# Prompt attention: the copy of the turned queries out of PSUM, shared between ScalarE and VectorE

**Profiler page.** The page is one execution under the profiler, slowest core; times in us unless marked ns, Lnnn a source line. Parts: engine busy times, 40 slices in busy tenths (PEclk is TensorE's granted clock), DMA queues, the critical chain, the costliest instruction groups (busy, mean ns, idle before and its releaser), DMA issues. The chain is left out here.

```text
span 2389.1 us, 39356 instructions
## 1 busy us (share of the span) xinstructions
PE 2298.6 (96%) x13280; PEld 1925.3 (81%) x13280; DVE 1430.4 (60%) x3080; ACT 1081.4 (45%) x2437; POOL 446.6 (19%) x338
## 2 busy tenths in 40 slices
PE   6999999999999899999999999999999999779998
PEld 6987987987987687877788888887998998557775
DVE  4666667667666533433752887741776776586532
ACT  4555456357257423423422433332767787432221
POOL 2054045036036000000320434310000000001100
PEclk9999999999999999999999999999999999979999
DMA  4322421421412643310145223222534365983310
GB/s 124 104 72 68 131 71 60 149 67 56 148 49 95 246 163 119 111 70 3 64 160 175 87 85 105 95 86 86 143 97 125 95 170 135 240 251 105 127 45 23
DMA packets 191792, 263.15 MB, mean 110 GB/s; under 512 B 33959, under 2 KB 127295, under 8 KB 189592
## 3 DMA queue, kind: packets, MB, share of 16 engines
q1 hardware_dynamic: 191640, 261.15, 35.5%
HBM read 195.61 MB, written 69.29 MB: 111 GB/s over the span
## 5 line engine op out<-in xcount | busy, mean ns | idle before, releaser
L870 PE MATMUL bank<-wh,uH 128*128 128x512 f32 x704 | 274.3, 390 | 0.0
L871 PE MATMUL bank<-wl,uH 128*128 128x512 f32 x704 | 274.0, 389 | 0.0
L872 PE MATMUL bank<-wh,uL 128*128 128x512 f32 x704 | 273.9, 389 | 0.0
L1832 ACT ACTIVATE sc<-sc,nmx 128x128 f32<-128x128 f32 (+1 forms) x384 | 169.7, 443 | 83.9 <-DVE nmx L1922 82.0
L2871 PE MATMUL bank<-uH,wxh 128*128 128x364 f32 (+1 forms) x504 | 166.2, 330 | 2.0 <-ACT raw L2490 1.1
L2872 PE MATMUL bank<-uL,wxh 128*128 128x364 f32 (+1 forms) x504 | 165.6, 329 | 0.0
L2873 PE MATMUL bank<-uH,wxl 128*128 128x364 f32 (+1 forms) x504 | 165.6, 329 | 0.0
L2078 PE MATMUL bank<-kT,qT 128*128 128x128 f32 (+1 forms) x768 | 162.3, 334 | 0.5 <-DVE nmx L1922 0.5
L2057 PE MATMUL bank<-vv,pT 128*128 128x64 f32 x1120 | 151.9, 271 | 6.4 <-DVE pT L1902 5.3
L870 PEld LDWEIGHTS bank<-wh,uH 128*128 128x128 f32 x704 | 132.1, 188 | 27.6
L872 PEld LDWEIGHTS bank<-wh,uL 128*128 128x128 f32 x704 | 132.1, 188 | 27.5
(11 more groups left out here) (398 smaller groups left out, 5502.2 us busy)
## 6 DMA issues: line engine op xcount, KB each, us to landing
mix<-scratch_acum SPq DMA_DIRECT2D x32, 512.0 KB, 3.8
yin<-scratch_yT SPq DMA_DIRECT2D x16, 1024.0 KB, 4.8
wr<-in_a_in_w SPq DMA_DIRECT2D x16, 1024.0 KB, 7.6
wx<-in_m_in_w SPq DMA_DIRECT2D x24, 512.0 KB, 3.8
scratch_q<-rot SPq DMA_DIRECT2D x48, 256.0 KB, 2.0
scratch_u<-ub SPq DMA_DIRECT2D x48, 256.0 KB, 3.0
u<-scratch_u SPq DMA_DIRECT2D x24, 512.0 KB, 5.3
qn<-scratch_q SPq DMA_DIRECT2D x46, 256.0 KB, 4.0
```

The costliest lines, as they stand in the source:

```text
L870: pe.matmul(bank[:, t % 3, :], high, whigh, start=(k == 0), stop=False)
L871: pe.matmul(bank[:, t % 3, :], high, wlow, start=False, stop=False)
L872: last = pe.matmul(bank[:, t % 3, :], low, whigh, start=False, stop=(k == KT - 1))
L1832: last = act.activation(v, v, ACT.Exp, bias=nmx[:, sl, head(j, x):head(j, x) + 1], accum_out=mxs[:, sl, AH + head(j, x):AH + head(j, x) + 1])
```

**Timings so far.**

| what | value |
|---|---|
| median of 3 runs | 2388.87 us (2387.53 to 2393.14) |
| the profiled execution, its own time | 2390.9 us |
| its span in the profile | 2389.1 us |
| TensorE matmul busy in the span | 2298.6 us (96%) |
| VectorE busy | 1430.4 us (60%) |
| ScalarE busy | 1081.4 us (45%) |
| prompt attention lies at about | 1664 to 2024 us |
| TensorE weight loads busy, 1910 to 2024 us | 100.59 of 114 us |
| VectorE busy, 1910 to 2024 us | 82.67 of 114 us |
| ScalarE busy, 1910 to 2024 us | 96.36 of 114 us |

**Task.**

```python
DILATION_GROUPS = ((128, 1), (512, 4), (2048, 16))      # window, dilation; 16 heads of 64, 4 key heads

def dilated_attend(q, kv_groups, rows_groups):
    for gi in range(N_DGROUPS):
        ...
        s = jnp.einsum('bqkrd,bqjkd->bqkrj', qg, kg).astype(jnp.float32)
        s = jnp.where(valid[None, :, None, None, :], s, -jnp.inf)
        lse = jax.nn.logsumexp(s, axis=-1)
        pr = jnp.exp(s - lse[..., None])
        o = jnp.einsum('bqkrj,bqjkd->bqkrd', pr.astype(vg.dtype), vg)
        outs.append(o.astype(jnp.float32))
        lses.append(lse)
    wts = jax.nn.softmax(jnp.stack(lses, axis=0), axis=0)
    o = jnp.sum(jnp.stack(outs, axis=0) * wts[..., None], axis=0)
```

**Change tried.** Of each query part of units 1 to 23, ScalarE now copies partitions 0 to 63 alone, and VectorE copies partitions 64 to 127, after it has masked pair 4 (first query part) or pair 6 (second) and copied the turned pair 2 or 4 out. VectorE's copy counts up a semaphore of its own, which an earlier stage has left at 1. TensorE waits for it too before it turns the next part through the same bank, and before the first scores of the next unit.

```diff
@@ take4(act, i, un, part)
             else:
-                for x in range(2):
+                for x in range(1 if un else 2):
                     hs_ = slice(64 * x, 64 * x + 64)
                     last = act.copy(qT[hs_, sl, 4 * (part - 1):4 * part, x, :], bank[hs_, b, :].rearrange("p (h n) -> p h n", h=4))
                 last.then_inc(f4["tr_ready"], 1)
+
+        half_ready, HALF0 = j3["tab_ready"], 1
+
+        def take_half(dve, i, un, part):
+
+            sl, hs_ = un % 2, slice(64, 128)
+            dve.wait_ge(f4["tr_full"], turn_of(i, 6, 3 * un + part + 1))
+            dve.tensor_copy(qT[hs_, sl, 4 * (part - 1):4 * part, 1, :],
+                            bank[hs_, 7, :].rearrange("p (h n) -> p h n", h=4)).then_inc(half_ready, 1)
@@ section4_vector, body
                     if st0 > 1:
                         evacuate(i, st0 - 2, kind if j > 1 else before)
+                    if j in (4, 6) and un < UN - 1:
+                        take_half(dve, i, un + 1, j // 2 - 1)
@@ turn4(pe, i, un, part)
             if un:
                 pe.wait_ge(f4["tr_ready"], turn_of(i, 6, 3 * un + part) if un > 1 or part else 2)
+                if un > 1 or part > 1:
+                    pe.wait_ge(half_ready, turn_of(i, 4, HALF0 + 2 * (un - 1) + max(0, part - 1)))
@@ section4_tensor, body
                 if un:
+                    pe.wait_ge(half_ready, turn_of(i, 4, HALF0 + 2 * un))
                     pe.wait_ge(f4["kp_ready"], turn_of(i, 2, un))
```

**After the run.** New time over old: 1.0045, so close to no change.

The changed kernel took 2402.84 us (median of 4 runs, 2400.35 to 2405.5) beside 2389.23 us before (4 runs, 2387.53 to 2393.14). The medians differ by 13.6 us; the ratio is worked out as 1.0045, about 11 us, with a 95% interval of 1.0027 to 1.0063. The kernel became slower. In the profiled executions the spans are 2400.7 and 2389.1 us. VectorE's busy time grew from 1430.4 to 1463.3 us, ScalarE's fell from 1081.4 to 1052.4.

A forecast was written before the change was run, and what follows sets the result against it. TensorE was taken to set the pace of the prompt attention, stopping for VectorE in one-tile units. 2388.9 + 4 (VectorE's copy) - 1.5 (ScalarE's shorter work) = about 2391 us, 8 in 10 between 2385 and 2398.

The forecast's parts named there:

- TensorE sets the pace: Prompt attention: TensorE hardly stops in two-tile units; in one-tile units 6.0 of 90 us idle ended with VectorE's copy.
- two-tile units have room for VectorE's copy: Two-tile units: 0.50 of the copy's 0.69 us falls into VectorE's wait, 0.2 into its lead over TensorE; cost nothing.
- ScalarE's relief: One-tile units: half of ScalarE's 1.17 us copy per part removed, 46 times; worth about 1 to 2 us over 13 units.
- The forecast's rival: One-tile units: pauses are late exponentials handed on; 0.6 us back in each of 13, 2381 us; faster by over 0.3%: 0.08.
- The step that failed: One-tile units: next mask and copy 0.7 us later, mostly absorbed by TensorE; 0.2 to 0.4 us a unit left, 3 to 5 us.
- The net of the forecast: Whole kernel: plus 4 us for VectorE's copy, minus 1.5 us for ScalarE's shorter work, on 2388.9 us: about 2391 us.

**Why the prediction was wrong.**

**The main cause.** The change made the kernel slower, because in the one-tile units (scores 128 wide) VectorE's copy of half the queries stands between two operations that TensorE's pace depends on. With the copy, VectorE's round from copying one pair's turned probabilities to masking the next pair's scores took 1.18 us instead of 0.39. The stage was measured by the intervals between ScalarE's copies of the turned keys, one for each unit. The loss that can be placed this way is some 7 us of the 11 that the ratio gives. Over the last twelve intervals, with the added copies of nine one-tile and three two-tile units, the changed kernel lost 6.4 to 6.6 us of some 158. The same copy in the kernel before, with nobody waiting for its result, lost 4.2 us of that; the waits of TensorE for the half, above all before the first scores of a unit, make up the other 2.2 us, which is net of what ScalarE's shorter work gave back. Putting the copy in front of the mask instead of behind it, with the same work on every engine, cut the loss to 1.9 us. The added waits alone, with ScalarE still copying both halves, cost nothing there (157.53 against 157.65 us).

**What bounds the stage.** The forecast said that TensorE sets the pace, that in one-tile units it stops for VectorE and not for ScalarE, and that two-tile units have room for VectorE's copy. That was right where a two-tile unit follows another: six such intervals kept their 110.11 us to 0.01 us. It missed where a one-tile unit follows: four such intervals, outside the disturbed stretch named below, grew by 0.15 to 0.23 us each, 0.7 us together, and by as much with the same copy that nobody waited for.

**ScalarE's relief.** Put at 1 to 2 us. With the upper half of the queries copied by nobody, the last twelve intervals were 0.4 us shorter. The forecast's rival, that late exponentials hold the one-tile units up and the relief gives 0.6 us in each, is refuted by that.

**The step that failed.** The forecast had VectorE's copy make the next mask 0.7 us later, let TensorE's turning of the next part and the 0.39 us that it stops already absorb most of that, and left 0.2 to 0.4 us a one-tile unit, 3 to 5 us over 13 of them. The added copies fall in 12 of the 13. The loss is 0.65 us in an interval that runs from pair 2 of a one-tile unit to pair 2 of the two-tile unit behind it (13.72 against 13.07 us), and 0.37 to 0.96 in those of one-tile units alone. Three things were mis-sized. VectorE's round grew by 0.79 us, and not by the 0.7 us that the copy lasts. TensorE's turning of the second query part did not hide the late turned probabilities: the product with the values behind it was 0.38 us late with the wait on the half and 0.39 without it. And the wait for the half at a unit's start, 0.30 us in the timeline, had no term of its own. The net of the forecast was 2 to 3 us; what the intervals show is 6.4 to 6.6 us in the last twelve, 0.2 us in the ninth and 0.4 us behind the last mark, some 7 us in all.

**The rest of the difference.** With these 7 us alone the forecast would have been about 2396 us, inside its range of 2385 to 2398; the measured 2402.84 us lies beyond it by what follows. The whole time grew by more than the intervals show: the ratios 1.0045 (1.0027 to 1.0063) and, on repeating, 1.0052 (1.0035 to 1.0068) are 11 and 12 us, with lower bounds of 6.5 and 8.4 us. The interval near the start of the attention, at two levels of the granted clock, was 12.60 us in the one trace of the kernel before and 14.05 to 15.00 us in all seven others, also where only the added waits differ (14.47 us) and where nothing in it differs, the half of the copy being left out only behind it (14.05 us). So most of its 1.9 to 2.4 us is not VectorE's copy, though this interval holds the added copies of a one-tile unit too, and a few tenths can be theirs. A stretch in the middle of the attention, where TensorE stops in both kernels, was 2.6 us longer in the first trace of the changed kernel and did not come back in the second (0.1 us). Outside these intervals the traces scatter by more than the rest: the first mark came at 1660.55 us in the trace of the kernel before and at 1662.83 to 1665.63 us in the seven others, and the stretch from the last mark to the end took 383.7 to 390.6 us. Whether the kernel before is really a few us faster in these places, or its one trace was a short one, stays open. The kernel before itself took 2389.23 us beside the changed kernel and 2393.91 and 2393.70 us in the later sessions.

**What to carry to other kernels.**

An engine that is idle for a quarter of a stage can still be on the path: look at what stands before and behind the place where work is added, and ask which consumer gets its input later. Put such work into the engine's own wait for its next input, not between an output that others wait for and the next step of the same chain; here that took the loss from 6.6 to 1.9 us, and not to nothing. And measure a cost by a mark that repeats within the stage: in two traces of the changed kernel eleven of the last twelve intervals agreed to 0.02 us, and one to 0.16, where whole times of one kernel scattered by 10 us or more.

**What the runs showed of the hardware.**

VectorE's operations do not follow one another alike. In the kernel before, the mask, which waits for other engines too, started 0.03 us before the end of the copy of turned probabilities ahead of it (1959.73 against 1959.76). An addition from SBUF with no wait, put into that place, started 0.08 us before that copy's end. The copy of the half from PSUM, with a wait on TensorE, started 0.04 us after it, and the mask 0.03 us after the half copy in turn. So the copy of 0.69 us and the addition of 0.68 us cost the round 0.79 and 0.55 us. No run isolates the reason, but the start of the attention in the kernel before narrows it:

```profile
1669.74 0.17 DVE L1922 TENSOR_SCALAR nmx<-mxs 128x2 f32<-128x2 f32 x1
1669.82 1.39 DVE L1928 COPY qT<-bank 64x512 f32<-64x512 f32 x2
1671.24 0.29 DVE L1918 CUSTOM_DVE_ANT_0 sc<-bank,win 128x128 f32<-128x128 f32 x1
...
1671.79 0.17 DVE L1922 TENSOR_SCALAR nmx<-mxs 128x2 f32<-128x2 f32 x1
1671.87 0.42 DVE L1902 COPY pT<-bank 128x256 f32<-128x256 f32 x1
```

L1928 copies both halves on VectorE, partitions 0 to 63 first. That first copy, with waits ahead of it and a PSUM source, started 0.09 us before the end of the operation ahead (1669.82 against 1669.91), and so did the copy of turned probabilities (1671.87 against 1671.96), which has waits, a PSUM source and a semaphore. So none of the three makes an operation start late by itself. The mask behind the copy of partitions 64 to 127 again started 0.03 us after its end. What the late ones have in common is that they begin at partition 64, or follow an operation that does; that this is the reason was not tried.

The Trainium skill ("VectorE: DVE Perf Modes", section "The DRAIN you can't avoid") has the next operation start only when the pipeline is empty, unless it is one of those that may start earlier, and a semaphore after each of eight copies cost nothing there. The traces have both kinds: the half copy started behind the end of the copy ahead, the addition 0.08 us before it. Two operations of one length differed by 0.24 us in the round, so a stand-in for an operation has to be that operation.

The Trainium skill has on the same page ("VectorE: DVE Perf Modes", section "The TRN2 errata") a table of operation costs, by which VectorE takes 120 cycles and one per element from PSUM at 0.96 GHz; an estimate from that page for 512 elements is 658 ns. The copies took 695 ns on average, on 64 partitions; the measurement decides.

The granted clock moved after idle stretches of TensorE: in the first trace of the changed kernel TensorE was busy 0.96 of 4 us, and the next 4 us had a granted clock of 0.50, the 1.2 GHz level; in the second it was busy 2.31 us, and the next 4 us had 0.74; in the kernel before it was busy 1.70 us, and the next 4 us had 0.62.
